# A gated-MLP and attention trunk: eight opening weight units cut by depth, first loads in no order of waits, squares added after X is complete

### Which function is being tuned?

```python
def rms_norm(x, g):
    xf = x.astype(jnp.float32)
    y = xf * lax.rsqrt(jnp.mean(xf * xf, axis=-1, keepdims=True) + EPS)
    return (y * g.astype(jnp.float32)).astype(x.dtype)
...
    z = jax.nn.gelu(h @ w_in)
    u, v = jnp.split(z, 2, axis=-1)
    v = layer_norm(v, ln_g, ln_b)
...
        if i % N_MIXERS == 0:
            h = h + gmlp_chunk_mixer(rms_norm(h, a_ln[j]), a_w_in[j], a_sgu_ln_g[j],
                                     a_sgu_ln_b[j], a_w_s[j], a_b_s[j], a_w_out[j])
```

### What was edited?

The first eight units now hold four tiles of each of two blocks: units 0 and 1 cover X blocks 0 to 3 for output pairs 0 and 1, units 2 and 3 X blocks 4 to 7, and so on; both accumulators are open until units 6 and 7. The first four weight loads wait for no load of x, and the last two loads of x are issued from the weights' queue, behind them. The squares of x go into U instead of two shared buffers and need not wait for GpSimd; GpSimd adds them once all of X is ready. The mean square is multiplied behind unit 7 instead of unit 5, and the warm-up multiplications before unit 0 are fewer.

```diff
@@ -83,6 +83,7 @@
 
 
 X_LOADS = (2, 2, 4, 4, 4)
+X_ON_ACT = 3
 
 
 C_ALN, C_SG, C_SB, C_BLN = 0, KT, 2 * KT, 3 * KT
@@ -312,6 +313,11 @@
 
             return ap[:, None, :].broadcast_to([P, n, S])
 
+        def load_x(eng, part):
+            at = sum(X_LOADS[:part])
+            eng.dma_start(h[:, at:at + X_LOADS[part], :], x_t[:, at:at + X_LOADS[part], :])\
+                .then_inc(x_landed[part], 16)
+
         block = ctx.enter_context(nc.Block())
 
 
@@ -322,10 +328,9 @@
 
             sp.dma_start(vecs[:, :], vecs_d).then_inc(vecs_landed, 16)
             for slot in range(RING):
-                if slot:
-
-                    sp.wait_ge(x_landed[slot + 1], 16)
                 load(slot, 0, slot)
+            for part in range(X_ON_ACT, len(X_LOADS)):
+                load_x(sp, part)
             with sp.Fori(1, UNITS // RING) as q:
                 for slot in range(RING):
 
@@ -366,11 +371,11 @@
 
             nc.gpsimd.memset(ssum[:, :], 0.0).then_inc(ss_clear, 1)
             pool.wait_ge(ss_clear, 1)
+            pool.wait_ge(x_ready, KT)
             for i in range(NORM_PAIRS):
                 pool.wait_ge(x_squared, i + 1)
                 wait_pos(pool, ss_added, i)
-                source = (tsum, hc)[i % 2]
-                nc.gpsimd.tensor_tensor(ssum[:, :], ssum[:, :], source[:, :, :].rearrange("p a b -> p (a b)"),
+                nc.gpsimd.tensor_tensor(ssum[:, :], ssum[:, :], U[:, pair_of(i), :].rearrange("p a b -> p (a b)"),
                                         ALU.add).then_inc(ss_added, 1)
             pool.dma_start(WS[:, :, :], ws_t).then_inc(ws_landed, 16)
             pool.dma_start(BS[:, :, :].rearrange("p a b -> p (a b)"), bs_row.partition_broadcast(P))\
@@ -544,39 +549,50 @@
                     last_block(1)
 
 
-            at = 0
-            for load, n in enumerate(X_LOADS):
-                act.dma_start(h[:, at:at + n, :], x_t[:, at:at + n, :]).then_inc(x_landed[load], 16)
-                at += n
+            for part in range(X_ON_ACT):
+                load_x(act, part)
 
             act.wait_ge(cleared, 5)
             nc.scalar.activation(std[:, 0:1], eps[:, :], ACT.Copy).then_inc(rms_ready, 1)
             act.wait_ge(vecs_landed, 16)
-            b = 0
-            for load, n in enumerate(X_LOADS):
-                act.wait_ge(x_landed[load], 16)
-                if load == 1:
-                    split_step(U_V, -2)
-                for _ in range(n):
+
+            def x_high(part):
+                act.wait_ge(x_landed[part], 16)
+                at = sum(X_LOADS[:part])
+                for b in range(at, at + X_LOADS[part]):
                     nc.scalar.activation(X[:, b, 0:S], h[:, b, :], ACT.Copy, scale=vec(GAINS[0] + b)).then_inc(x_hi, 1)
-                    b += 1
-                if load == 3:
-                    split_step(U_V, -1)
-            for s in range(4):
-                for i in (2 * s, 2 * s + 1):
-                    wait_pos(act, ss_added, i - 1)
-                    nc.scalar.activation((tsum, hc)[i % 2][:, :, :], h[:, pair_of(i), :], ACT.Square)\
-                        .then_inc(x_squared, 1)
+
+            def x_squares(a, b):
+                for i in range(a, b):
+                    nc.scalar.activation(U[:, pair_of(i), :], h[:, pair_of(i), :], ACT.Square).then_inc(x_squared, 1)
+
+            x_high(0)
+            split_step(U_V, -2)
+            x_high(1)
+            split_step(U_V, -1)
+            x_high(2)
+            split_step(U_V, 0)
+            split_step(U_V, 1)
+            x_high(3)
+            x_high(4)
+            x_squares(0, 2)
+            split_step(U_V, 2)
+            x_squares(2, 4)
+            split_step(U_V, 3)
+            x_squares(4, 6)
+            split_step(U_V, 4)
+            x_squares(6, 8)
+            for s in range(5, 12):
                 split_step(U_V, s)
-
-            for s in range(4, 12):
-                split_step(U_V, s)
-                if s == 5:
+                if s == 7:
+                    gelu_evac(P_V, 0, 0, 0, V, U_V + 7)
+                if s == 8:
                     rms(0)
-                if s in (6, 7):
-                    gelu_evac(P_V, 0, s - 6, 0, V, U_V + 4)
-                if s >= 8:
-                    gelu_evac(P_V + 1, 1, s % 4, 1, V, U_V + 8)
+                if s == 9:
+                    gelu_evac(P_V, 0, 1, 0, V, U_V + 7)
+                    gelu_evac(P_V + 1, 1, 0, 1, V, U_V + 8)
+                if s == 11:
+                    gelu_evac(P_V + 1, 1, 1, 1, V, U_V + 8)
             with act.Fori(1, KT // 4) as i:
                 for s in range(4, 12):
                     c = s // 4 - 1
@@ -744,6 +760,10 @@
             def scale_pair(pair, s, added=0):
 
                 sum_pair(pair, s, added)
+                scale_summed(pair)
+
+            def scale_summed(pair):
+
                 dve.wait_ge(pair_summed, pair + 1)
                 nc.vector.tensor_tensor(gu[:, :, 2:S + 2], tsum[:, :, :], over(rinv, 2), ALU.mult)\
                     .then_inc(pair_taken, 1)
@@ -824,20 +844,22 @@
             dve.wait_ge(vecs_landed, 16)
             x_low(0, 0)
             split_step(U_V, -2)
-            for pr in range(1, NORM_PAIRS):
+            x_low(0, 1)
+            split_step(U_V, -1)
+            x_low(0, 2)
+            x_low(0, 3)
+            split_step(U_V, 0)
+            split_step(U_V, 1)
+            for pr in range(4, NORM_PAIRS):
                 x_low(0, pr)
-                if pr == 3:
-                    split_step(U_V, -1)
-            for s in range(4):
+            for s in range(2, 12):
                 split_step(U_V, s)
-
-            for s in range(4, 12):
-                split_step(U_V, s)
-                if s == 5:
+                if s == 7:
+                    sum_pair(P_V, 0, 0)
+                if s == 8:
                     inverse_rms(0)
-                if s == 6:
-                    scale_pair(P_V, 0)
-                if s == 8:
+                    scale_summed(P_V)
+                if s == 9:
                     scale_pair(P_V + 1, 1)
             with dve.Fori(1, KT // 4) as i:
                 for s in range(4, 12):
@@ -1056,10 +1078,10 @@
             def normed_ready(n):
                 return lambda kt: pe.wait_ge(x_ready, KT * n + kt + 1)
 
-            def product(u0, p0, pairs, moving, k_tiles, needs, n=None, ms_at=3):
-
-
-                two_pairs(u0, p0, moving, k_tiles, needs, (lambda k: mean_square(n) if k == ms_at else None)
+            def product(u0, p0, pairs, moving, k_tiles, needs, n=None):
+
+
+                two_pairs(u0, p0, moving, k_tiles, needs, (lambda k: mean_square(n) if k == 3 else None)
                           if n is not None else None)
                 per = 4 * k_tiles // UT
                 with pe.Fori(1, pairs // 2) as i:
@@ -1078,11 +1100,18 @@
                             multiply(ud + 44 * i + 11 * c + n, (11 * c + n) % RING, tiles_of(c % 2, hid, FB, n), needs)
 
             pe.wait_ge(warm_set, 2)
-            for n, (tile, cols) in enumerate(((warm_r, 512),) * 16 + ((warm_r, P),) * 8 + ((warm_b, 512),) * 6):
+            for n, (tile, cols) in enumerate(((warm_r, 512),) * 16 + ((warm_r, P),) * 6 + ((warm_b, 512),) * 2):
                 nc.tensor.matmul(acc[1][:, 1, 0:cols], tile[:, 0:P], tile[:, 0:cols], start=True, stop=True)
             pe.wait_ge(cleared, 5)
             pe.wait_ge(ident_set, 1)
-            product(U_V, P_V, KT // 2, X, KT, normed_ready(0), 0, ms_at=5)
+            for n in range(2 * RING):
+                k0, p = KT // 4 * (n // 2), n % 2
+                multiply(U_V + n, n % RING, [(acc[p][:, b, :], X, k0 + t, k0 + t == 0, k0 + t == KT - 1)
+                                             for b in range(2) for t in range(KT // 4)],
+                         normed_ready(0) if n % 2 == 0 else None)
+            mean_square(0)
+            with pe.Fori(1, KT // 4) as i:
+                two_pairs(U_V + 8 * i, P_V + 2 * i, X, KT)
 
 
             for k in range(KT * KT // UT):
@@ -1285,7 +1314,8 @@
     qkv = b_w_qkv.reshape(D, 3, GROUPS, HEADS, E).transpose(3, 2, 1, 0, 4)
     qk = qkv[:, :, 0:2][..., np.array(head_order())].reshape(HEADS, 2 * GROUPS, D, E)
     qkv = np.concatenate([qk, qkv[:, :, 2]], 1)
-    parts = [w_in[KT:], w_in[:KT], blocks(a_w_out), ffn[0], blocks(down[0]),
+    opening = w_in[KT:KT + 4].reshape(2, 2, 4, KT // 4, P, P).transpose(2, 0, 1, 3, 4, 5)
+    parts = [opening, w_in[KT + 4:], w_in[:KT], blocks(a_w_out), ffn[0], blocks(down[0]),
              qkv.reshape(-1, P, E), blocks(b_w_o), ffn[1], blocks(down[1])]
     tiles = np.concatenate([p.reshape(-1, P, P) for p in parts])
     return np.ascontiguousarray(tiles.reshape(UNITS, UT, P, P).transpose(0, 2, 1, 3)).reshape(UNITS, P, UC)
```

### What does the profiler show before the change?

One profiled execution on the slowest core, in us unless ns is written; L12 is line 12 of the kernel. 1 busy time (PEld: TensorE's weight loads), 2 busy tenths in 40 slices (PEclk: granted clock), 3 DMA queues, 4 the chain that ended last, 5 costly groups with the idle time before them and its releaser, 6 DMA issues.

```text
span 2313.4 us, 38095 instructions
## 1 busy us (share of the span) xinstructions
PE 2293.3 (99%) x13098; PEld 1996.2 (86%) x13098; DVE 1487.3 (64%) x1764; ACT 1275.1 (55%) x1587; POOL 104.3 (5%) x85
## 2 busy tenths in 40 slices
PE   8999999999999999999999999999999999999998
PEld 6888888888888888888888888888888888888887
DVE  6578666666666655556666666686666666654443
ACT  5455466666666644445554555556666666654443
POOL 3122100000000000000000000010000000000000
PEclk8999999999999999999999999999999999999999
DMA  6545555555555555555555555555555555555554
GB/s 236 190 160 163 189 184 182 185 187 188 184 187 185 186 187 186 186 186 193 171 169 170 163 164 171 165 168 188 188 183 189 183 189 182 183 189 188 185 184 134
DMA packets 115477, 419.21 MB, mean 181 GB/s; under 512 B 12832, under 2 KB 12960, under 8 KB 115168
## 3 DMA queue, kind: packets, MB, share of 16 engines
q1 hardware_dynamic: 114192, 413.43, 54.9%
q0 software_dynamic: 512, 2.95, 0.4%
q10 hardware_dynamic: 720, 2.10, 0.2%
HBM read 416.33 MB, written 2.10 MB: 181 GB/s over the span
## 4 chain that ended last, share of the span: by engine, by line
PE 95%; DVE 2%; POOL 1%; issue 1%; DMA 1%; ACT 1%; ACTq 0%; DVEq 0%; POOLq 0%
PE acc L1023 58%; PE acc L1024 29%; PE acc L1027 3%; PE acc L1026 2%; DVE X L740 1%; POOL vsum L398 1%; PE sc_ps L1164 0%; PE sc_ps L1144 0%; PE sc_ps L1151 0%; DVE w_lo L724 0%; DMA h<-x_t 0%; DMA raw<-w_stream 0%; PE sc_ps L1159 0%; PE sc_ps L1143 0%; PE misc L1135 0%
## 5 line engine op out<-in xcount | busy, mean ns | idle before, releaser
L1023 PE MATMUL acc<-X,w_hi 128*128 128x512 f32 x4200 | 1504.4, 401 | 7.4 <-DVE X L740 6.2
L724 DVE TENSOR_TENSOR w_lo<-raw,w_hi 128x1024 fp32r<-128x1024 f32 x784 | 968.8, 1242 | 538.5 <-ACT w_hi L435 537.8
L1024 PE MATMUL acc<-X,w_lo 128*128 128x256 f32 x4200 | 1182.8, 282 | 0.0
L435 ACT ACTIVATE w_hi<-raw 128x1024 fp32r<-128x1024 f32 x784 | 825.5, 1058 | 478.8 <-PE acc L1024 379.7
L1023 PEld LDWEIGHTS acc<-X,w_hi 128*128 128x128 f32 x4200 | 792.1, 189 | 188.6 <-DVE w_lo L724 5.4
L1024 PEld LDWEIGHTS acc<-X,w_lo 128*128 128x128 f32 x4200 | 797.1, 190 | 11.9
L1023 PE MATMUL acc<-hid,w_hi 128*128 128x512 f32 x1376 | 487.5, 398 | 0.0
L1024 PE MATMUL acc<-hid,w_lo 128*128 128x256 f32 x1376 | 387.5, 282 | 0.0
L1023 PEld LDWEIGHTS acc<-hid,w_hi 128*128 128x128 f32 x1376 | 259.3, 188 | 62.3
L1024 PEld LDWEIGHTS acc<-hid,w_lo 128*128 128x128 f32 x1376 | 258.5, 188 | 1.4
L445 ACT ACTIVATE hc<-acc 128x512 f32<-128x512 f32 x104 | 62.1, 597 | 163.6 <-PE acc L1027 163.4
(11 more groups left out here) (161 smaller groups left out, 1330.1 us busy)
## 6 DMA issues: line engine op xcount, KB each, us to landing
raw<-w_stream SPq DMA_DIRECT2D x784, 512.0 KB, 3.5
out<-out_sb SPq DMA_DIRECT2D x8, 256.0 KB, 2.9
h<-x_t ACTq DMA_DIRECT2D x3, 512.0 KB, 7.0
WS<-ws_t POOLq DMA_DIRECT2D x1, 1024.0 KB, 8.2
BS<-bs_row POOLq DMA_DIRECT2D x1, 1024.0 KB, 11.3
mask<-mask_d POOLq DMA_DIRECT2D x1, 576.0 KB, 3.9
h<-x_t ACTq DMA_DIRECT2D x2, 256.0 KB, 4.7
rope<-rope_d POOLq DMA_DIRECT2D x1, 256.0 KB, 3.0
```

The costliest lines, as they stand in the source:

```text
L435: nc.scalar.activation(w_hi[slot][:, :], raw[slot][:, :], ACT.Copy).then_inc(hi_ready, 1)
L724: nc.vector.tensor_tensor(w_lo[slot][:, :], raw[slot][:, :], w_hi[slot][:, :], ALU.subtract)\
L1023: nc.tensor.matmul(bank, hi, moving[:, kt, :], start=first, stop=False)
L1024: op = nc.tensor.matmul(bank[:, S:2 * S], lo, moving[:, kt, 0:S], start=False, stop=False)
```

### How fast was the old version?

| | |
|---|---|
| time, median of 3 runs | 2314.38 us (2314.14 to 2314.61) |
| the profiled execution: its time / its span | 2315.18 us / 2313.4 us |
| TensorE (PE) busy, share of the span | 99% |
| VectorE (DVE) / ScalarE (ACT) / GpSimd (POOL) busy | 64% / 55% / 5% |
| granted TensorE clock, mean over the span | 0.996 |
| HBM read | 416.33 MB, 181 GB/s over the span |

### Did it help?

Run time stayed within half a per cent, down by 0.31%.

| | before | after |
|---|---|---|
| median of 9 runs each | 2314.52 us | 2307.38 us |
| lowest to highest | 2313.69 to 2315.53 | 2305.89 to 2308.57 |
| profiled execution: time / span | 2315.18 / 2313.4 us | 2308.32 / 2306.6 us |

The ratio is 0.9969, 95% interval 0.9960 to 0.9977: 7.1 us, or 0.31%, less. The forecast was 2305 us.

A forecast was written before the change was run, and what follows sets the result against it. TensorE was taken as the bound, with 12.9 us at stake in the opening; after waits and small gaps of 1 to 2 us each, it ends near 36.5 instead of 46.3 us: about 9.5 us less, 2305 us, range 2301.5 to 2310.

The forecast's parts named there:

- The bound: Whole kernel: TensorE bounds it and never stands still after 30 us; only the opening has something to give back.
- the three losses: Opening, 12.9 us at stake: unit 1 landing at 13.6 us, low parts of X taking 8.30 us, clock at 0.50.
- side risk: Opening: small gaps keep the clock at 0.50, 0.69 us a pair; 64 pairs take 44 us, time 2323 us.
- what comes back: Opening: mean square behind unit 7 waits 1 to 2 us for GpSimd's additions; small gaps cost another 1 to 2 us.
- small gaps before units 1, 4 and 5: Opening, on TensorE: short waits before these three units, costing 1 to 2 us together.
- the prediction's own ends: End of the opening: near 36.5 us after the change instead of 46.3 us, given as about 9.5 us less.
- the sum kept 9.94: Opening: first unit starts at 9.94 us; eight units and the mean square without a gap, 23.5 us, end at 33.4 us.
- a danger on the other side: Opening: small gaps let the clock fall early and stay at 0.50; opening ends near 55 us, time 2323 us.
- The reason given for the first units: Opening: the first four X blocks feed two units instead of one; no separate size given.

### Why was the prediction right, and where it missed?

**Main cause.** The kernel is 7.1 us faster because TensorE's first eight weight units run without the stops they had: they end at 32.8 us at full clock, where the eight units with the mean square among them ended at 46.3 us at a clock that was at half from about 17 to 30 us; with the mean square behind them they now end at 37.8 us. Two causes of those stops were undone, and each shows by itself. With the load order of before put back alone, TensorE stood still 3.5 us before unit 1 again and the kernel took 2310.34 us, 3.0 us more than the changed kernel. With GpSimd's later additions (a buffer for every square, and the sum begun only when X is complete) put alone into the kernel before, eight low parts of X took 3.25 us instead of 8.30 and the kernel took 2311.88 us, 2.7 us less than without. The two numbers are not shares of one sum: in each of these kernels the same wait for the norm's sum takes some of the gain away. What the new order of ScalarE's and VectorE's work is worth by itself, and the shorter warm-up (the first unit starts at 9.30 us instead of 9.94), was not tried.

**The bound and the three losses** were read rightly. The prediction took TensorE as what bounds the kernel, and laid the loss in the opening to three things: unit 1 landing late, low parts of X slowed by GpSimd's additions, and the half clock behind both. (That TensorE never stands still later was a little strong: it was idle for 4.8 of the 2254 us from 46 to 2300.) Unit 2 was placed at 15 us and began at 15.01; X complete at 20 us, and it was at 18.65. GpSimd's end was put near 35 us and came at 35.7, in part by luck: the eight additions took 16.9 us, about 2 us more than was left for them, but began 1.2 us earlier than placed. As a side risk, a tile pair at half clock was priced at 0.69 us; in the traces of both kernels it is 0.64.

**The step that was mis-sized is what comes back.** The prediction gave the mean square a wait of 1 to 2 us behind unit 7 and small gaps before units 1, 4 and 5 another 1 to 2 us. The gaps were one of 0.52 us. The wait was 2.97 us, and the prediction did not count what followed it: the clock fell to 0.50 for 5.8 us, so the mean square took 2.07 us instead of 0.86 (1.2 us more), and six tile pairs of unit 8 lost 1.7 us. Together that is 5.9 us where 1 to 2 stood, in a profiled execution that took 0.94 us more than the median; with GpSimd's wait for X left out, the same 2.97 us of idle time was followed by only 3.0 us of half clock. With the mean square moved behind one more unit, the idle time before it and the half clock were both gone and the kernel took 2303.43 us, 3.95 us less. So the change gave 7.1 us instead of 9.5 (the prediction's own ends, 46.3 and 36.5 us, are 9.8 apart). That it is not further off is partly luck: the smaller gaps, and a first unit that starts at 9.30 us where the sum kept 9.94, gave back about 1.6 us. The clock's fall was priced only as a danger on the other side, from gaps early in the opening, and came from the one long wait at its end.

**The reason given for the first units was not needed.** The prediction counted it as a gain that the first four X blocks feed two units instead of one. With the old units put back alone the kernel took 2305.92 us, no slower: TensorE lost 3.3 us to waits for X at a clock that stayed at 1.00, and won back the wait for the sum, which was ready at 35.2 us. The end of GpSimd's sum, not the arrival of X, set the end of the opening in the changed kernel.

**GpSimd's wait for X was not needed either.** Without that wait alone the kernel took 2307.30 us, the same. By the trace it is the new order of the work that keeps the additions behind the low parts there: VectorE begins the last eight low parts at 15.4 us, and ScalarE makes the first squares at 17 to 18 us, when VectorE has nearly finished X. With two buffers for the squares instead of eight, alone, the kernel took 2306.66 us, the same too. The wait and the buffers were not undone together, and the new order not by itself, so what keeps the low parts fast in the changed kernel is argued and not shown.

### What carries over to other kernels?

When a front of the work is made faster, look for the result that a slow engine makes beside it, and place the instruction that wants it where there is still other work to do; here one unit later gave 4 us. Price a wait of TensorE with what the clock does after it: in the profiled execution 2.97 us idle cost 5.9 us. Undo each part of a bundle alone: three parts here (the units by depth, GpSimd's wait for X, a buffer for every square) changed nothing when undone one at a time, in a kernel whose opening ended with the wait for the sum.

### What did the runs show of the hardware?

GpSimd and VectorE took turns. In the changed kernel GpSimd's first addition, begun 0.3 us before VectorE's splits of weights, took 1.32 us; beside the splits the additions came every 2.23 us (20.25 to 22.48), and VectorE, in the timeline, made six low parts of weights in 13.27 us:

```profile
19.09 13.27 DVE L740 TENSOR_TENSOR w_lo<-raw,w_hi 128x1024 fp32r<-128x1024 f32 x6 [0.44 <-ACT w_hi L440]
```

That is 2.21 us each, where one alone took 1.23: one addition for one split, so both lose. Where VectorE had pauses (with two buffers for the squares), the median addition took 1.30 us. The Trainium skill, page "SBUF — State Buffer", section "SBUF: two separate sides", says that the port pair which VectorE and GpSimd share is a lock held for a whole instruction, with a VectorE operation on two SBUF inputs and a GpSimd one that reads SBUF excluding each other. The trace agrees in kind: the step of 2.2 us is far above the longer of the two alone (1.32 us), though somewhat below their sum (2.55 us). The Trainium skill, page "Perfetto Trace Analysis", section "GPSIMD Engine Instruction", advises to time GpSimd from start to start instead of by the reported duration; here that is 2.23 against 2.10 us.

One gap's length did not tell whether the clock falls: it stayed at 1.00 over a gap of 2.15 us (with the old units, behind another gap of 1.12 us), and fell to half behind one of 2.01 us (with two buffers for the squares, behind one of 0.72 us), and behind those of 2.97 and 3.5 us. The time at half level differed too: behind 2.97 us idle it was 5.8 us in the changed kernel and 3.0 us in the one without GpSimd's wait for X. These runs cannot say why.
